# Fillers of zeros on TensorE, squares added on VectorE, and an earlier first weight in an eight-core two-block layer kernel

**Profile.** The page is one execution under the profiler, slowest core; times in us unless marked ns, Lnnn a source line. Parts: engine busy times, 40 slices in busy tenths (PEclk is TensorE's granted clock), DMA queues, the critical chain, the costliest instruction groups (busy, mean ns, idle before and its releaser), DMA issues.

```text
span 800.3 us, 13595 instructions; the slowest of 8 cores (793.0 to 800.3 us)
## 1 busy us (share of the span) xinstructions
PE 708.7 (89%) x5230; PEld 572.4 (72%) x5230; DVE 530.4 (66%) x944; ACT 440.5 (55%) x674; POOL 176.3 (22%) x239
## 2 busy tenths in 40 slices
PE   0899799999999999899797795899997997798996
PEld 0688668889998889778365564677766895677784
DVE  4647975877774434331664766679867776798886
ACT  6547824746433334321565564667755638677774
POOL 6700046006200001000001599964300000000000
PEclk9989989999999999999999898989997998899998
DMA  8442043323462115346213493567567753799893
GB/s 252 138 139 74 27 138 105 85 90 85 114 141 81 34 48 140 96 127 191 79 55 120 137 303 131 187 209 232 191 222 246 233 185 117 238 302 324 287 319 131
DMA packets 35967, 127.08 MB, mean 159 GB/s; under 512 B 4304, under 2 KB 4960, under 8 KB 35648
## 3 DMA queue, kind: packets, MB, share of 16 engines
q1 hardware_dynamic: 32112, 113.21, 44.0%
q0 software_dynamic: 3792, 13.01, 6.6%
HBM read 121.99 MB, written 4.21 MB: 158 GB/s over the span
## 4 chain that ended last, share of the span: by engine, by line
PE 70%; issue 9%; DVE 8%; POOL 5%; ACT 4%; DMA 4%; SPq 0%; POOLq 0%; ACTq 0%; DVEq 0%
PE PS L1711 12%; PE PS L1702 11%; PE PS L1771 7%; PE PS L1773 6%; PE PS L1772 6%; PE PS L1763 6%; PE PS L1659 4%; POOL diag L951 3%; PE PS L1730 2%; PE PS L1857 2%; DVE wl L1289 2%; DMA raw<-in_w 2%; DVE hl L1334 2%; ACT wh L1024 1%; DMA wide<-in_wide 1%
## 5 line engine op out<-in xcount | busy, mean ns | idle before, releaser
L1289 DVE TENSOR_TENSOR wl<-raw,wh 128x1024 fp32r<-128x1024 f32 x206 | 258.4, 1272 | 83.8 <-ACT wh L1024 81.3
L1024 ACT ACTIVATE wh<-raw 128x1024 fp32r<-128x1024 f32 x206 | 215.7, 1057 | 142.9 <-PE PS L1773 47.6
L1771 PE MATMUL PS<-hh,wh 128*128 128x512 f32 (+2 forms) x288 | 110.4, 383 | 6.0 <-DVE hl L1334 3.3
L1773 PE MATMUL PS<-hh,wl 128*128 128x512 f32 (+2 forms) x288 | 105.4, 366 | 0.0
L1772 PE MATMUL PS<-hl,wh 128*128 128x512 f32 (+2 forms) x288 | 105.3, 366 | 0.0
L1711 PE MATMUL PS<-wh,HOh 128*128 128x512 f32 x184 | 78.7, 428 | 8.7 <-DVE HOl L1337 4.7
L1711 PE MATMUL PS<-wh,HOl 128*128 128x512 f32 x184 | 76.1, 414 | 0.0
L1711 PE MATMUL PS<-wl,HOh 128*128 128x512 f32 x184 | 75.9, 412 | 0.0
L1771 PEld LDWEIGHTS PS<-hh,wh 128*128 128x128 f32 x288 | 56.9, 198 | 15.5 <-DVE hl L1334 3.7
L951 POOL TENSOR_SCALAR diag<-ident,par 128x128 f32<-128x128 f32 x74 | 64.1, 883 | 0.0
L1773 PEld LDWEIGHTS PS<-hh,wl 128*128 128x128 f32 x288 | 56.5, 196 | 9.1
(11 more groups left out here) (342 smaller groups left out, 1298.6 us busy)
## 6 DMA issues: line engine op xcount, KB each, us to landing
raw<-in_w SPq DMA_DIRECT2D x206, 512.0 KB, 5.6
wide<-in_wide POOLq DMA_DIRECT2D x5, 512.0 KB, 5.2
X<-in_x SPq DMA_DIRECT2D x8, 256.0 KB, 6.9
X<-in_x SPq DMA_DIRECT2D x2, 1024.0 KB, 13.3
sqw<-in_x POOLq DMA_DIRECT2D x8, 256.0 KB, 4.3
l_s<-LT POOLq DMA_DIRECT2D x2, 1024.0 KB, 6.1
TT<-t_s POOLq DMA_DIRECT2D x8, 256.0 KB, 6.2
t_s<-TT POOLq DMA_DIRECT2D x2, 520.0 KB, 9.6
```

What stands on the lines that cost most here:

```text
L1024: A(wh[:, c % 4], raw(c), ACT.Copy).then_inc(s["whi"], 1)
L1289: TTo(wl[:, c % 4], raw(c), wh[:, c % 4].bitcast(F32), ALU.subtract).then_inc(s["wlo"], 1)
L1771: mm(dst, wh[:, c % 4, cut], hh[:, k, cols], start=k == 0, stop=False)
L1773: last = mm(dst, wl[:, c % 4, cut], hh[:, k, cols], start=False, stop=k == KT - 1)
```

**Starting point.**

| what | us |
|---|---|
| median of 3 runs | 805.5 (800.26 to 810.59) |
| profiled execution, its own time | 802.11 |
| its span on the slowest core (core 1) | 800.3 |
| spans of the eight cores | 793.0 to 800.3 |

**Reference program.**

```python
def rmsnorm(x, w):
    xf = x.astype(jnp.float32)
    y = xf * lax.rsqrt(jnp.mean(xf * xf, axis=-1, keepdims=True) + EPS)
    return (y * w.astype(jnp.float32)).astype(x.dtype)

def hybrid_layer(x, norm1_w, w_in, ...):
    h = rmsnorm(x, norm1_w)
    proj = h @ w_in                      # q, k, v, z, b, a of a gated delta rule; q, k, v of dilated attention
    ...                                  # short convolution, gated delta rule, attention, gated output
    x = x + jnp.concatenate([o_a, o_b], axis=-1) @ w_out
    ...                                  # second norm, gated feed-forward with a short convolution

def second_block(x, ...):                # gating unit, 31-tap convolution, feed-forward, final norm
```

**Change tried.**

- TensorE's list gets eight more stages `warm`: fp32 matmuls of `ones` by the zeros of `TTf`, 128x512, into bank 2. Five need nothing; three need the first three quarters of chunk 0, one each.
- The first half's squares are added on VectorE (stage `sqv`, same buffers and the same waits) and no longer on GpSimd. The second half's stay there.
- SP issues the weights of chunk 0 behind two tiles of x and ahead of the other six, those of chunk 1 behind all eight, then the tables, then X[1].
- `par` comes in two transfers: its first eight columns (the norm's weight) first, the rest with the tables. ScalarE and VectorE wait for the first part at their start, VectorE for the rest ahead of the first `scale`.
- ScalarE runs one small Square on a constant ahead of everything, which brings its table in.
- In the planner `ba` costs 3.7 instead of 5.78, and transfers that wait for transfers on the same queue no longer carry the extra 2.0. All lists are made anew from this.

```diff
+WARM = 5
 TOOK = {
+    'sqv': 0.62, 'warm': 0.86,
-    'alo': 0.82, 'alo_': 0.29, 'ba': 5.78, 'bacopy': 0.62, ...
+    'alo': 0.82, 'alo_': 0.29, 'ba': 3.7, 'bacopy': 0.62, ...
     def weights(self, n):
         last = raw_before(n)
-        self.put("sp", 1.5, "load", n, after=([("wlo", last)] if last is not None else []) + ...)
+        first = [("xload", 0, 1)] if n == 0 else [("xload", 0, KT - 1)] if n == 1 else []
+        self.put("sp", 1.5, "load", n, after=first + ([("wlo", last)] if last is not None else []) + ...)
     def norm(self, r, x, free=lambda k: (), width=NQ):
         for k in range(KT):
-            self.put("act", e, "sq", r, k, after=x(k) + [("sum", r - 1)] + [("sqadd", r, k - 3)] * (k > 3))
+            self.put("act", e, "sq", r, k, after=x(k) + [("sum", r - 1)] + [("sqadd" if r else "sqv", r, k - 3)] * (k > 3))
             if k:
-                self.put("pool", 0.75, "sqadd", r, k, after=[("sq", r, 0), ("sq", r, k)])
-        self.put("pe", 1.7, "sum", r, after=[("sqadd", r, KT - 1)] + [("bacopy", 0)] * r)
+                self.put("pool" if r else "dve", 0.75, "sqadd" if r else "sqv", r, k, after=[("sq", r, 0), ("sq", r, k)])
+        self.put("pe", 1.7, "sum", r, after=[("sqadd" if r else "sqv", r, KT - 1)] + [("bacopy", 0)] * r)
     def phase_one(self):
         at = 0
+        for i in range(WARM):
+            self.put("pe", 1.7, "warm", i)
+        for i in range(3):
+            self.put("pe", 0.86, "warm", WARM + i, after=[("mm", 0, i)])
         for a in range(2):
             for i in range(2 if a else KT):
-                self.put("sp", 4.0 if a else 1.1, "xload", a, i, after=[("load", 1)] * a)
+                self.put("sp", 4.0 if a else 1.1, "xload", a, i, after=[("constants", 0)] * a + [("load", 0)] * (i > 1) * (a == 0))
             if a == 0:
-                self.put("sp", 2.0, "constants", 0, after=[("load", 0), ("xload", 0, KT - 1)])
+                self.put("sp", 2.0, "constants", 0, after=[("load", 0), ("load", 1), ("xload", 0, KT - 1)])
     def place(self):
             for w in after[stage]:
-                ready[w] = max(ready[w], end + self.LATE[e])
+                ready[w] = max(ready[w], end + (0.0 if e == "sp" == self.engine[w] else self.LATE[e]))
         def _(sp):
-            sp.dma_start(par[:], a_in["par"]).then_inc(params_loaded, 16)
+            sp.dma_start(par[:, 0:C_CONV], a_in["par"][:, 0:C_CONV]).then_inc(norm_loaded, 16)
                 if stage[0] == "constants":
+                    sp.dma_start(par[:, C_CONV:], a_in["par"][:, C_CONV:]).then_inc(params_loaded, 16)
         def _(act):
-            act.wait_ge(params_loaded, 16)
+            act.wait_ge(constants_set, 1)
+            A(small[:, 127:128], ones[:, 0:1], ACT.Square)
+            act.wait_ge(norm_loaded, 16)
         def _(dve):
-            dve.wait_ge(params_loaded, 16)
+            dve.wait_ge(norm_loaded, 16)
+                elif name == "sqv":
+                    k = stage[2]
+                    dve.wait_ge(*at("sq", 0, k))
+                    if k > 1:
+                        dve.wait_ge(*at("sqv", 0, k - 1))
+                    TTo(square(0), square(0), square(k), ALU.add).then_inc(s["sqv"], 1)
                     if (a, u) == (0, 0):
                         dve.wait_ge(constants_set, 1)
+                        dve.wait_ge(params_loaded, 16)
         def _(pe):
+                elif name == "warm":
+
+                    mm(PS[:, 2, :], ones[:], TTf[:].rearrange("p h t -> p (h t)"), start=True, stop=True)
```

More of the change, by code:

```diff
@@ L197 @@
 OUTS = {6: (96, 32, 0), 7: (0, 128, HALO)}
-SHARES = {"rrep": "rt", "w34": "glu", "gt": "gbias", "vmm": "gbias", "utr": "gbias", "eq": "t1", "bahi": "bacopy", "sg": "gv", "rb": "bat",
+SHARES = {"sqv": "scale", "rrep": "rt", "w34": "glu", "gt": "gbias", "vmm": "gbias", "utr": "gbias", "eq": "t1", "bahi": "bacopy", "sg": "gv", "rb": "bat",
           "cneg": "ccen", "cadd": "ccen", "cvar": "ccen", "crec": "ccen", "cn": "ccen", "cbc": "cmean", "csum": "cmean", "csq": "chi", "csd": "chi", "csilu": "chi",
@@ L211 @@
 TOOK = {
+    'sqv': 0.62, 'warm': 0.86,
     'AT': 1.16, 'D': 1.04, 'E': 0.66, 'K': 0.63, 'LT': 1.04, 'SU': 1.09, 'St': 1.16, 'T4': 0.72, 'T5': 0.72, 'U4':
     0.46, 'U5': 0.46, 'U6': 0.46, 'V': 0.49, 'aghi': 0.72, 'aglo': 0.73, 'ahi': 0.36, 'ahi_': 0.32,
-    'alo': 0.82, 'alo_': 0.29, 'ba': 5.78, 'bacopy': 0.62, 'bahi': 0.5, 'balo': 0.34, 'bat': 0.35, 'cadd': 0.32,
+    'alo': 0.82, 'alo_': 0.29, 'ba': 3.7, 'bacopy': 0.62, 'bahi': 0.5, 'balo': 0.34, 'bat': 0.35, 'cadd': 0.32,
     'cbc': 2.13, 'ccen': 0.72, 'ccopy': 0.66, 'chi': 0.52, 'clo': 0.6, 'cmean': 0.79, 'cn': 0.72, 'cneg': 0.2,
@@ L256, in weights @@
         last = raw_before(n)
-        self.put("sp", 1.5, "load", n, after=([("wlo", last)] if last is not None else []) + ([("hm", PAIR_OF[last])] if last in PAIR_OF else []) + ([("ol", 7)] if 2 <= raw_slot(n) and n < DENSE_RING + RAW else []))
+        first = [("xload", 0, 1)] if n == 0 else [("xload", 0, KT - 1)] if n == 1 else []
+        self.put("sp", 1.5, "load", n, after=first + ([("wlo", last)] if last is not None else []) + ([("hm", PAIR_OF[last])] if last in PAIR_OF else []) + ([("ol", 7)] if 2 <= raw_slot(n) and n < DENSE_RING + RAW else []))
         self.put("act", 0.95, "whi", n, after=[("load", n)] + ([("mm", n - 4, len(parts(n - 4)) - 1)] if n >= 4 else []))
@@ L778, in program @@
         vt, ug, um = sb("vt", [P, GH, OWN]), sb("ug", [P, GH, OWN]), sb("um", [P, GH, OWN])
-        s = {name: sem("s_" + name) for name in plan.family if name not in ("load", "xload", "again", "conv0")}
+        s = {name: sem("s_" + name) for name in plan.family if name not in ("load", "xload", "again", "conv0", "warm")}
         s.update({name: s[to] for name, to in SHARES.items()})
@@ L784, in program @@
         again_loaded = [sem(f"again_loaded{i}") for i in range(2)]
-        params_loaded, tables_loaded, ba_loaded, ident_loaded, out_stored = (sem(n) for n in ("params_loaded", "tables_loaded", "ba_loaded", "ident_loaded", "out_stored"))
+        norm_loaded, params_loaded, tables_loaded, ba_loaded, ident_loaded, out_stored = (sem(n) for n in ("norm_loaded", "params_loaded", "tables_loaded", "ba_loaded", "ident_loaded", "out_stored"))
         blocks_out, inverse_out, zeros_out = sem("blocks_out"), sem("inverse_out"), sem("zeros_out")
@@ L1031, in _ @@
                         if k > 3:
-                            act.wait_ge(*at("sqadd", r, k - 3))
+                            act.wait_ge(*at("sqadd" if r else "sqv", r, k - 3))
                         A(square(k), X[r][:, k], ACT.Square).then_inc(s["sq"], 1)
@@ L1798, in _ @@
                 elif name == "sum":
-                    pe.wait_ge(*at("sqadd", c, KT - 1))
+                    pe.wait_ge(*(at("sqadd", c, KT - 1) if c else at("sqv", c, KT - 1)))
                     if c:
```

**After the run.** New time over old: 0.9931, so faster.

| | before | after |
|---|---|---|
| median, 20 runs each, us | 803.17 | 798.31 |
| ratio, 95% interval | | 0.9931 [0.9901, 0.996] |
| profiled execution, its own time | 802.11 | 793.29 |
| its span on the slowest core | 800.3 (core 1) | 791.5 (core 6) |

The change gains some 5.5 us (0.0069 x 803; 3.2 to 8.0 by the interval). 799.5 was forecast, to be held against the median.

What follows compares the result with a forecast made beforehand. TensorE was taken to bound the kernel: sum 1 earlier by 1.75 us plus 18 products ahead of it, 4.1, gives 5.9; 802.1 becomes 796.2, plus 3.4 to the median 799.6, stated as 799.5, range 789 to 804.5.

Steps and rivals of the forecast that it cites:

- Transfers, table load, squares on VectorE: At the start: first x pair and square at 6.4 us, hl at 0.75, last hl ending at 19.7 against 22.3.
- Zeros: Ahead of chunk 0: five fillers last until 7 to 12.5 us, delaying products by 1.5 at most; clock effect open.
- Rival 2: At the start: zeros don't hold TensorE's clock, products run at half clock; 2.6 us gained, 802.9; chance 0.10.
- Order: TensorE's new list: 18 of chunk 1's 24 products pass ahead of sum 1, worth 4.1 us.
- Rival 3: Sum 1 stays ahead of all chunk 1, so second-half adds alone decide; slower, 807.2 at the upper bound; chance 0.08.
- Second half's adds: GpSimd's adds ahead of sum 1: 23.3 to 34.8 us, plus 1.0 beside taps; sum 1 at 35.8, 1.75 earlier.
- What holds the wait: TensorE's wait at sum 1, from 29.9 to 35.8 us, is for GpSimd's second-half adds, with half clock behind it.
- rival 1: TensorE has no wait at sum 1 and goes on through chunk 1; 14.6 us gained, 790.9; chance 0.25.
- What is gained up to chunk 1 is carried on: TensorE has no gap from chunk 1's result to 80 us, so the forecast's 5.9 us gain stays.
- Until 80 TensorE sets the pace, and the stretch behind is fed by it, so it reaches the end.: Behind chunk 1: the 5.9 us gained early reaches the kernel's end in full.
- rival 4: Changed lists behind the start, between 80 and 100 us, worth a few us either way: 795 to 806; chance 0.05.

Runs made afterwards that it cites:

- e_ba578: The changed kernel with the planner's cost of ba at 5.78 again instead of 3.7; ratio to the kernel before 0.9957, span 793.3 us (before, its group: 796.6).
- e_sumlate: The changed kernel with sum 1 put behind chunk 2's products as well; ratio to the kernel before 0.9863, span 788.7 us (changed kernel 789.0).
- e_addslate: The changed kernel with GpSimd's second-half adds held until bacopy 0 is done; ratio to the kernel before 0.9932, span 786.4 us (changed kernel 789.0).
- e_onlyba: The kernel before with only the planner's cost of ba changed, 3.7 instead of 5.78; ratio to the kernel before 0.9965, span 792.1 us (before 795.6).
- e_nofill: The changed kernel without its eight matmuls on zeros; ratio to the kernel before 0.9933, span 790.1 us (changed kernel 789.0).

**Why the prediction was right, and where it was not.**

The time held: 799.5 against 798.31, a gain of 5.9 against about 5.5. Several of the steps behind it did not, and their errors cancelled; that the number is so close is luck in part.

- *Transfers, table load, squares on VectorE.* Right in kind, late in size. The first square is at 7.60 (forecast 6.4), the last hl ends at 20.6 to 21.4 (19.7), hl takes 0.75 as forecast.
- *Zeros.* The five end at 8.33, within the forecast's 7 to 12.5, and delay nothing. They do not keep the clock for chunk 0: behind 3.91 us of idling the first products come 0.43 apart again, but this falls into the waits for hl, and from 16.3 on products come 0.23 apart. Rival 2 is out.
- *Order.* 18 products ahead of sum 1 were forecast; it was all 24, so this term is 5.5 and not 4.1. 18 is the list that ba at 5.78 gives (e_ba578). Rival 3, sum 1 ahead of chunk 1, is out.
- *Second half's adds: a mis-sized term.* Sum 1 was forecast at 35.8, with 1.75 us of gain; it starts at 37.57, with none (bounds 33.3 to 39.2). The length was right: 12.33 against 11.5 + 1.0 (11.4 and 11.5 on cores 1 and 2, where the taps took 5.0 and 5.2 instead). By the rule of the Trainium skill (SBUF — State Buffer, "Who interferes with whom") it would have been, as an estimate, 11.5 + 2.25 = 13.75. The trace is shorter, but VectorE paid too: 1.86 on three taps (4.17 for 2.31) and 1.09 on wl (2.29 for 1.20). A tap and an add together take 1.71, where one after the other would be 0.75 + 1.28 = 2.03: most of full exclusion, not all. What was late is the start: 25.18 instead of 23.3. ScalarE has the second half's first square at 22.43, then root's table load (1.28) and root, and only at 24.49 the second square, for which the first add waits.
- *What holds the wait.* The forecast has a wait at sum 1 for GpSimd alone. VectorE's chain behind the taps is as late, and TensorE meets it first. With sum 1 moved out of the way the wait stays (e_sumlate); with the adds moved away from the taps it goes (e_addslate). This is also why rival 1, no wait and 14.6 gained, did not come.
- *"What is gained up to chunk 1 is carried on": the step that failed.* The gain is 8.7 at chunk 1 and 4.2 at chunk 2. With sum 1 where it was and all 24 products ahead of it the forecast's own sum gives 5.5, and five cores have 5.5 at chunk 2. On the other three chunk 5's weights are late, a wait that the sum does not have, and 2.1 are left.
- *"Until 80 TensorE sets the pace, and the stretch behind is fed by it, so it reaches the end."* This held for what was left: 4.2 at chunk 2, 4.3 at half 1's first result. In e_onlyba, too, 3.1 at chunk 1 are 3.4 at half 1's last result. But 3.4 more come inside half 1, where TensorE idles 2.2 us less, nearly all of it the wait for the inverse's transfer. The sum does not have this; it is of the kind that rival 4, with 0.05, leaves open. e_ba578 shows what the lists behind are worth: 0.6 later at chunk 2, it loses about 3 us of span.

So some 4.3 us came by the way that was forecast and 3.4 by another, and 6.6 of these 7.7 are found in the span. What stays open is why chunk 5's weights are late on core 0, and what the late tables cost in the three kernels with the second half's adds on VectorE.

**What to carry to other kernels.**

Where a planner makes the lists, a corrected cost is a change of its own: run it alone first. Here it gave half of the gain, while the early weights, taken back alone, cost nothing. Ahead of a wait that several engines feed, moving one of them only shows the next, so look for what makes both late (here two engines that slow each other). Follow a gain chunk by chunk to the end, on every core, and compare two lists only at points that have the same work ahead of them: the gain of 1.6 at chunk 7 was 4.3 with the order taken out. An engine's list also holds back what stands behind a step, so when a step leaves an engine, look at which transfers stood behind it and where they go now.

**What the runs showed of the hardware that was not expected.**

- A wait of 0.80 to 1.73 us on TensorE cost 1.7 us more in clock on the mean of the cores: the 24 products behind took 7.0 to 8.2 us on six cores (0.30 to 0.36 apart), and 5.4 on the two that waited 1.46 and 1.73. With six products or three zeros in the wait they came 0.24 apart on all eight.
- VectorE and GpSimd slow each other both ways: three taps 2.31 alone, 4.1 to 5.2 beside adds; seven adds 10.7 to 13.0, where a single one alone takes 1.28. The same program came out in two ways on the cores of one execution (e_nofill: adds 11.5 and taps 5.2, or adds 12.3 and taps 4.3 to 4.6).
- With that difference of 0.8 us went which transfer was first, on all 24 cores of the changed kernel, e_nofill and e_sumlate: short adds, GpSimd's 1.6 MB; long adds, the weights of chunk 5. ScalarE waited for these weights 4.9 to 7.1 us on the five cores of e_nofill with GpSimd first, and 1.7 to 2.1 on the other three.
- A zeros matmul of 512 fp32 columns takes 0.9 us (two passes of 0.45; 2.7 us for three, with the products behind at full clock), so it is dear in a short wait.
